# Another order of an expert's rows over the partitions: sixteen at a time, every other sixteen reversed

## The edit

The table of ranks by partition gets other values. `ROWS` is 64; the table has 64 columns, one for each partition of an expert, and holds the rank of the row that stands there.

```diff
     n = np.arange(ROWS)
-    t[:, C_IOTA + 4 * (n % 8) + n // 8 % 4 + 32 * (n // 32)] = n
+    t[:, C_IOTA + n // 16 * 16 + np.where(n // 16 % 2, 15 - n % 16, n % 16)] = n
```

## The program it belongs to

```python
g_idx = top_1(softmax(xt @ w_rg + b_rg))          # 4 groups
e_top, e_idx = top_2(softmax(e_logits in group))  # 8 experts in each
gates = one_hot(g_idx * 8 + e_idx) * e_w          # two experts of 32 for each token
for e in range(32):
    he = silu(xt @ w_gate[e]) * (xt @ w_up[e])    # 1024 x 256 each
    out += gates[:, e:e+1] * (he @ w_down[e])     # 256 x 1024
x = x + gt2 * rmsnorm(out, g_post2)
```

## Where the time went without the edit

| | |
|---|---|
| median of 3 runs | 663.42 us (656.15 to 663.68) |
| the profiled execution's own time | 666.58 us |
| its span in the profile | 664.8 us |
| TensorE busy | 592.2 us (89%) |
| VectorE / ScalarE / GpSimd busy | 266.0 / 153.7 / 56.1 us |
| mean granted TensorE clock | 0.977 of full speed |
| DMA | 178.79 MB, mean 269 GB/s over the span |

### One profiled run, no edit

The page is one execution under the profiler, slowest core; times in us unless marked ns, Lnnn a source line. Parts: engine busy times, 40 slices in busy tenths (PEclk is TensorE's granted clock), DMA queues, the critical chain, the costliest instruction groups (busy, mean ns, idle before and its releaser), DMA issues.

```text
span 664.8 us, 9900 instructions
## 1 busy us (share of the span) xinstructions
PE 592.2 (89%) x3973; PEld 351.2 (53%) x3973; DVE 266.0 (40%) x494; ACT 153.7 (23%) x316; POOL 56.1 (8%) x79
## 2 busy tenths in 40 slices
PE   0899999999999999999999978998999998787874
PEld 0666565655755455554444575465555555444521
DVE  1413999999444324430543472110111010000156
ACT  3311000011234444441232341111111111111152
POOL 6000000000000000000000001111211111111001
PEclk9999999999799899999999998999999999999997
DMA  9999956000003975005511994899999999999898
GB/s 333 354 369 395 410 219 254 2 12 1 1 1 116 402 294 209 1 0 218 224 63 64 388 378 172 305 389 417 422 424 422 422 423 422 423 424 426 351 346 258
DMA packets 48648, 178.79 MB, mean 269 GB/s; under 512 B 5444, under 2 KB 11941, under 8 KB 36298
## 3 DMA queue, kind: packets, MB, share of 16 engines
q1 hardware_dynamic: 41296, 164.31, 61.9%
q0 software_dynamic: 6016, 12.10, 5.4%
q10 hardware_dynamic: 1274, 1.52, 0.6%
HBM read 163.31 MB, written 21.78 MB: 278 GB/s over the span
## 4 chain that ended last, share of the span: by engine, by line
PE 62%; DMA 23%; issue 4%; SPq 3%; PEld 3%; DVE 2%; ACT 2%; POOLq 0%; PEldq 0%; DVEq 0%; ACTq 0%
PE ps L1584 12%; PE ps L1838 10%; PE ps L1977 9%; DMA arena<-in_w_up 7%; DMA arena<-in_w_ada 6%; DMA arena<-in_w_down 5%; PE ps L1999 5%; PE ps L1585 3%; PE ps L1589 3%; PE ps L1797 3%; PE ps L1830 3%; SPq L524 2%; PE ps L1602 2%; PE ps L1784 2%; DMA arena<-y_d 2%
## 5 line engine op out<-in xcount | busy, mean ns | idle before, releaser
L1977 PE MATMUL ps<-arena 128*64 128x256 f32 x992 | 114.6, 388 | 13.0 <-DMA arena<-in_w_up 10.0
L1584 PE MATMUL ps<-arena 128*128 128x512 f32 x200 | 103.1, 597 | 0.7 <-issue 0.6
L1977 PEld LDWEIGHTS ps<-arena 128*64 128x64 f32 x992 | 73.7, 140 | 56.6 <-issue 13.5
L1194 DVE SCALAR_TENSOR_TENSOR arena<-arena 128x655 f32<-128x655 f32 x116 | 94.7, 894 | 0.4 <-issue 0.2
L1838 PE MATMUL ps<-arena 128*128 128x512 f32 x160 | 69.7, 593 | 1.9 <-DVE arena L1312 1.0
L1589 PE MATMUL ps<-cst,arena 128*128 128x128 f32 (+2 forms) x341 | 49.2, 292 | 21.8 <-DVE arena L1133 17.2
L1585 PEld LDWEIGHTS ps<-arena 128*128 128x128 f32 x200 | 38.0, 190 | 47.8 <-issue 47.8
L1999 PE MATMUL ps<-arena 128*64 128x512 f32 x256 | 58.4, 597 | 4.4 <-DMA arena<-in_w_down 1.7
L1589 PEld LDWEIGHTS ps<-cst,arena 128*128 128x128 f32 (+2 forms) x341 | 42.3, 177 | 31.5 <-issue 25.2
L1502 DVE TENSOR_TENSOR arena<-arena,ps 128x256 f32<-128x256 f32 x16 | 6.7, 422 | 117.2 <-PE ps L1977 117.2
L1838 PEld LDWEIGHTS ps<-arena 128*128 128x128 f32 x160 | 30.0, 190 | 38.1 <-issue 37.0
(11 more groups left out here) (288 smaller groups left out, 602.3 us busy)
## 6 DMA issues: line engine op xcount, KB each, us to landing
arena<-in_w_up SPq DMA_DIRECT2D x15, 2048.0 KB, 28.0
arena<-in_w_down SPq DMA_DIRECT2D x15, 2048.0 KB, 30.1
arena<-in_w_gate SPq DMA_DIRECT2D x14, 2048.0 KB, 23.3
arena<-in_w_ada SPq DMA_DIRECT2D x12, 2048.0 KB, 14.1
y_d<-arena SPq DMA_DIRECT2D x1, 5120.0 KB, 29.8
arena<-y_d SPq DMA_DIRECT2D x10, 512.0 KB, 9.1
arena<-in_w_out SPq DMA_DIRECT2D x1, 4096.0 KB, 13.8
arena<-ada_d SPq DMA_DIRECT2D x8, 512.0 KB, 7.1
```

What stands on the lines that cost most here:

```text
L1194: ins = dve.scalar_tensor_tensor(dst, src, w, dst, ALU.mult, ALU.add)
L1584: mm(pp(name)[:, 0:TS], lhs(k), rhs_s(k), start=k == 0, stop=k == steps - 1)
L1977: last = mm(ps[a:a + ROWS, bank, n * FE:(n + 1) * FE], src[:, k, a:a + ROWS], w[:, j, k * FE:(k + 1) * FE], start=k == 0, stop=k == KD - 1)
```

## Forecast, written ahead of the run

The prediction took DMA transfers to bound the expert stage's end, the most loaded of 16 engines setting it. About two thirds of 11 us, 7 to 8 us, plus perhaps 0.5 us for first gathers, gave 671 us, from 660 to 684.

## Timing with the edit

New time over old: 1.0058, so slower.

| | before | after |
|---|---|---|
| median | 663.68 us (656.15 to 664.24, 7 runs) | 666.84 us (662.48 to 668.59, 7 runs) |
| ratio | | 1.0058, 95% interval 1.0030 to 1.0087 |
| profiled execution: own time, span | 666.58, 664.8 us | 666.84, 665.0 us |

The kernel is slower by 0.58%, which is 3.9 us of 663.68 (the medians differ by 3.2 us), and the interval leaves out 1. The two profiled executions hide this, since their spans differ by 0.2 us only. In the execution after, the expert stage began 2.4 us earlier (the first gather was issued at 393.79 us, before at 396.21 us), though the code ahead of it is the same in both. So the stage has to be read by itself.

The account below looks back on a forecast made before the run.

Parts of the forecast that it names:

- bound by transfers where it ends: Expert stage's end: DMA engines 98% or more busy nearly throughout from slice 25 on, at 422 GB/s; last weights set the end.
- The division by groups of four neighbouring partitions: Gathers and scatters: old layout puts five of 40 rows in each of eight groups; new, eight in two, four in six.
- The strongest rival: Gathers and scatters divided by partition modulo 16: 12 us come off, giving 651 us; faster by over 2% had chance 0.05.
- the product of rows and price: 16 gathers and 15 scatters: 1.8 rows more on the heaviest engine, 31 × 1.8 × 0.19 = 11 us.
- two thirds: Share of the 11 us expected to show, 7 to 8 us, since some transfers end before the queue is deep.
- The price of 0.19 us for a row: Engine time for a 4 KB row, from q0 holding 5.4% of 16 engines' span for 12.10 MB.
- The early gathers: First gathers of the expert stage, 7.92 us on the chain, may lose 0.5 us more.

## Afterwards

### Why the prediction was right, and where its sizes were off

The main cause: the new order puts more rows of the gathers and scatters on the same few DMA engines (218 on the fullest group of partitions, 179 before, counted from the routing), and the engine with the most rows delivers its share of the last weights later. The sixteen landings of the last load of weights lie 17.6 us apart with the new order and 9.8 us with the old. The mean DMA engine stood idle for 6.9 us in place of 3.2 us before the last weight landed, in one trace of each. That is 3.7 us, against 0.58% or 3.9 us measured (interval 0.30% to 0.87%).

- The stage is bound by transfers where it ends. This held: while all engines have work, the rate stays at 418 to 425 GB/s with the new order, 417 to 426 with the old. Nothing is lost in throughput; the loss is in how unequally the engines finish. The prediction read 98% or more of busy time from slice 25 on; the rows say 90% or more, and the rate was 305 and 389 GB/s in slices 25 and 26. The argument does not hang on it.
- The division by groups of four neighbouring partitions, with those 32 further on again the same, was assumed. It held. An order that moves 48 of 64 ranks but leaves each group its rows took 1.0033 times the time of before (1.0000 to 1.0066), with a tail of 8 us. An order that fills one group after another took 1.0206 times, with a tail in which half of the engines work alone. Two other divisions fall by the same counts: by eight neighbouring partitions, or by four with those 64 further on, the new order and the one that fills the groups would both have 248 rows on the fullest class, yet they took 1.0058 (1.0030 to 1.0087) and 1.0206 times (1.0149 to 1.0263).
- The Trainium skill (DMA: Bandwidth & Descriptors, The descriptor swizzle) states this division for a plain transfer to 128 partitions. The orders measured here agree for an indirect one (1.0033 against 1.0206), though no trace names the engine of a packet.
- The strongest rival, a division by the partition modulo 16 and 12 us gained, fell. By it the new order is nearly even (159 rows on the fullest class, 208 before), yet it lost 3.9 us; and the order that leaves the groups alone but is most uneven modulo 16 (248 rows) lost at most 0.66% by its interval.
- That single transfers become slower is not the main cause. A gather landed 0.3 us later in the median (8.5 against 8.2 us), and TensorE's own waits for the gathers into the arena were 2.6 us against 2.9 us before. With the ranks counted backwards in every second pair, each transfer is as uneven as without that, but the sum over all of them is more even: 210 rows on the fullest group in place of 248 with the filled groups, 171 in place of 218 with the new order. Then the loss of the filled groups fell from 13.6 to 7.0 us, and the new order took 1.0012 times the time of before (0.9976 to 1.0049). That a small part of the loss comes from single transfers is not excluded: the filled groups with every second pair turned have fewer rows on the fullest group than the new order (210 against 218) and still lost more (7.0 against 3.9 us, with intervals that overlap).
- The step that was mis-sized is the count of rows in the product of rows and price, 11 us, of which two thirds, 7 to 8 us, were to show; 3.9 us did. The 1.8 rows more in each of 31 transfers, 56 in all, came from 40 rows for every expert, which the old order divides evenly. The experts have 22 to 66 rows, and the old order was not even itself: its fullest group has 179 rows where the mean is 154. The new one has 218, so 39 rows more, 1.26 per transfer. With 39 rows the prediction's own price and its two thirds give 39 × 0.19 × 2/3 = 4.9 us, inside the measured interval of 2.0 to 5.8 us.
- The price of 0.19 us for a row, from the queue's share, is too high for the change if all of it is to show: 3.9 us over 39 rows is 0.10 us, between 0.05 and 0.15 by the interval. With the two thirds it is 0.13 us, within that. The filled groups, with 69 rows more, lost 13.6 us, 0.20 us for a row (0.14 to 0.25). So the loss grows faster than the fullest group's rows, or the true price is near 0.145 us at the edge of both intervals; this was not settled. For the first speaks that with the filled groups the rate fell to 405 GB/s already ahead of the tail. A row of 4 KB at one sixteenth of the 422 GB/s would take 0.155 us.
- The early gathers were to lose up to 0.5 us. The two traces can't show it: the stage's first 50 us differed by more than that, in part for another reason. Before, TensorE's granted clock was at the lower of its two levels for 3.4 us where it stayed at the upper one after, and 64 matmuls took 8.66 us in place of 7.08 us. The gather that takes 7.92 us on the chain before took 7.03 us after.

### What to carry to other kernels

When a stage is bound by transfers, look at how the DMA share falls at its end: a slow fall says that the engines are unequally loaded, even where the rate was full throughout. Small indirect transfers that repeat one pattern add up on the same engines; spread them by the sum over all transfers, and changing the pattern from one transfer to the next helps even where each is uneven (here it took the loss of the most uneven order from 13.6 to 7.0 us). Look also at how far apart the landings of one load lie. The spans of two single executions, and even the same stage in both, can differ by as much as the effect, so its size comes from repeated runs.

### What the runs showed of the hardware

- GpSimd's queue moves 12.10 of the 178.79 MB; with nothing changed but the partitions that its rows use, the tail at the end of the weights took 14 us in place of 7 us.
- The sixteen landings of one load of weights drift apart over the stage: from 0.7 us for a load issued early in it to 9.8 us for the last one with the old order and 17.6 us with the new. With one group filled after another they were 27.5 us apart for a load issued at 536 us, and 22.7 to 26.5 us for the later ones.
- With one group filled after another, the last weight landed 23 us after the first engines had run dry (rate 250 GB/s or less from 617 to 625 us), and the kernel took 2.06% longer than with the old order, with the same instructions, packets and bytes.
